# Output projections whose last steps run by halves of the token tiles, and the sums behind the norms reordered, in a two-layer trunk on one core

## The chip, the cores and the metric

The kernel runs on one core of a Trainium2 chip. The metric is the device time of one execution in microseconds (us), as a median over runs. The core's engines are called PE (TensorE, matrix products and transpositions), DVE (VectorE), ACT (ScalarE), POOL (GpSimd) and SP (the queue from which the transfers are issued). Each works through its own list of instructions in order, and they meet at semaphores.

## The reference

The input is 1024 tokens of 1024 numbers. There are two layers, a gated linear attention and a chunked gMLP, each followed by a SwiGLU network, all in float32. In front of each of the four parts stands a root-mean-square norm, and one more at the end:

```python
def rms_norm(x, g):
    xf = x.astype(jnp.float32)
    y = xf * lax.rsqrt(jnp.mean(xf * xf, axis=-1, keepdims=True) + EPS)
    return y.astype(x.dtype) * g
...
def swiglu(h, w_gate, w_up, w_down):
    return (jax.nn.silu(h @ w_gate) * (h @ w_up)) @ w_down
...
    return o.reshape(B, S, H * dv) @ w_out          # gla_mixer
...
    return (u * sv.reshape(B, S, E)) @ w_out        # gmlp_mixer
```

The output of each part is added to the residual, of which the next norm is taken. The four matrix products that end the parts (two with `w_out`, two with `w_down`) are the output projections.

## The kernel before, in words

After the attention's chunks the program is a list of phases: ao (output projection of the attention), f0 (gate and up products of the first SwiGLU), d0 (its down projection), v and gu (the gMLP's input products), go (its output projection), f1, d1 (second SwiGLU). ao, d0, go and d1 are D phases, f0 and f1 U phases.

**Products.** Each float32 product is three products of rounded parts (high by high, high by low, low by high), three matmuls at L610 to L612. The high parts are made by ACT (weights at L674, the other operand at L692), the low parts by POOL (weights, L678) and DVE (the other operand, `cut_stationary_lo`, L696). Each matrix product is done by a Winograd scheme: the operands are cut into quarters, and seven products of quarters or of sums of quarters (S1 to S4 of the one, T sums of the other) give the result. `ORDER` is the order of the seven; product 6 is added in PSUM onto the bank that holds product 1, product 5 onto the same, product 4 onto product 7.

**Steps.** A D phase has 7 products of `pairs` steps (4 in ao, 11 in d0 and d1, 12 in go). A step is 4 token tiles times 3 matmuls of 512 columns. At the start of step g ACT cuts the weights of step g+5 and the other operand of step g+5 (it waits until step g-1 is finished), POOL and DVE cut their low parts.

**Adds.** When a product is finished, DVE adds its four banks to the residual rows in `r_all` (`add`, L1755, semaphore `added`). In `d_phase` of DVE this stands at the first step of the next product, behind that step's cut for products 1, 2, 6, 3 and 5, and ahead of it for product 7. The left half of the lower rows gets the last product's four adds in `head`.

**Norms.** ACT squares and sums a row of residual tiles (`square`), DVE scales it in place (`apply`, L1725 and L1730) once the residual has been stored to HBM (`r_stored`). Tiles 0 to 3 are normed during the D phase, tiles 4 to 7 in `head`. The next phase then needs sums of the normed quarters: sum1 and sum3 on POOL (L1189, L1194), sum2 and sum4 on DVE (L1743, L1750), each per tile, where sum2 needs sum1 and sum4 needs sum2. Each quarter or sum is turned by PE (`turn_op`, L2408, four transpositions a turn; 8 turns in the D phase and 20 in the next), rounded by ACT (`turned_hi`, L1408), and its low part is made by DVE (`turned_lo`, L1737). Products 6, 3, 5, 7 and 4 of the next phase wait for the turned sums. A U phase has two steps a product, v has four.

## Time and profile before

| what | value |
|---|---|
| median of 3 runs | 2666.89 us (2665.75 to 2667.17) |
| the profiled execution, its own time | 2664.3 us |
| its span, first to last instruction | 2662.5 us |
| PE busy | 2551.1 us, 96% |
| DVE, POOL, ACT busy | 1719.2, 1289.1, 1105.9 us |
| mean granted clock of PE | 0.984 of full |

The engines' busy times say that PE sets the time and that some 111 us of the span are its idle time. Idle time of another engine costs nothing by itself. Stretches with a lower granted clock lengthen PE's work without showing as idle.

### The profile page before, as it was taken

What the parts mean: (1) busy time and instruction counts of PE and PEld (TensorE: products, weight loads), DVE (VectorE), ACT (ScalarE), POOL (GpSimd) and SP (SyncE); (2) the same over time, 40 slices, a digit from 0 to 9 for tenths busy, and PEclk for the clock granted to TensorE, in tenths of its full rate; (3) what the DMA queues carried; (4) which work ended last, traced back from release to release, by engine and by line L of the source; (5) the groups of instructions that cost most, each with busy time, mean ns of one, the idle gap of its engine ahead of it and who ended that gap; (6) DMA issues with size and microseconds to landing.
All of it is one profiled execution on the core that took longest, in us unless ns stands there. A gap on an engine that the chain in (4) does not pass through costs nothing.

```text
span 2662.5 us, 33617 instructions
## 1 busy us (share of the span) xinstructions
PE 2551.1 (96%) x11752; PEld 2107.8 (79%) x11752; DVE 1719.2 (65%) x2197; ACT 1105.9 (42%) x1952; POOL 1289.1 (48%) x989
## 2 busy tenths in 40 slices
PE   7999999879999999998999999989997999999998
PEld 6787888668888888887888788878886888888886
DVE  4224657767777865566666798856566787556556
ACT  4124766443333344454333333334444333334444
POOL 2134445445555555445666454535444555555543
PEclk9999999889999999999999999999998999999999
DMA  5673225215666648654887355477632566425864
GB/s 191 218 257 117 77 82 197 95 52 198 213 216 213 216 143 307 194 194 132 292 299 244 127 165 177 159 281 242 212 124 80 190 214 223 136 80 185 277 191 143
DMA packets 305517, 489.30 MB, mean 184 GB/s; under 512 B 32274, under 2 KB 128147, under 8 KB 305364
## 3 DMA queue, kind: packets, MB, share of 16 engines
q1 hardware_dynamic: 305364, 487.32, 55.0%
q8 instruction: 89, 1.46, 0.2%
q14 instruction: 64, 0.52, 0.1%
HBM read 326.15 MB, written 152.70 MB: 180 GB/s over the span
## 4 chain that ended last, share of the span: by engine, by line
PE 81%; DVE 8%; ACT 4%; issue 3%; DMA 2%; POOL 1%; SPq 1%; DVEq 0%; ACTq 0%
PE ps L610 26%; PE ps L611 25%; PE ps L612 25%; DVE vn L2128 1%; PE ps L2408 1%; PE ps L2336 1%; DVE r_all L1755 1%; DVE s_ring L696 1%; DVE r_all L2099 1%; PE ps L2379 1%; DVE r_all L1730 1%; ACT ring_hi L674 1%; DVE r_all L1889 0%; PE ps L2386 0%; DMA stage<-in_a_w_in 0%
## 5 line engine op out<-in xcount | busy, mean ns | idle before, releaser
L678 POOL TENSOR_TENSOR ring_lo<-stg,ring_hi 128x512 fp32r<-128x512 f32 x682 | 968.7, 1422 | 992.0 <-ACT ring_hi L674 991.6
L674 ACT ACTIVATE ring_hi<-stg 128x512 fp32r<-128x512 f32 x682 | 430.4, 631 | 1109.5 <-PE ps L612 1043.3
L610 PE MATMUL ps<-xh_all,ring_hi 128*128 128x512 f32 x1568 | 617.1, 394 | 15.9 <-DVE r_all L2099 15.7
L611 PE MATMUL ps<-xl_all,ring_hi 128*128 128x512 f32 x1568 | 613.4, 391 | 0.0
L612 PE MATMUL ps<-xh_all,ring_lo 128*128 128x512 f32 x1568 | 612.9, 391 | 0.0
L696 DVE TENSOR_TENSOR s_ring<-s_stage,s_ring 128x512 fp32r<-128x512 f32 x242 | 304.2, 1270 | 233.8 <-ACT s_ring L692 233.4
L610 PE MATMUL ps<-ring_hi,s_ring 128*128 128x512 f32 x1064 | 418.8, 394 | 18.1 <-DVE r_all L1755 10.6
L611 PE MATMUL ps<-ring_lo,s_ring 128*128 128x512 f32 x1064 | 416.6, 392 | 0.0
L612 PE MATMUL ps<-ring_hi,s_ring 128*128 128x512 f32 x1064 | 416.4, 391 | 0.0
L610 PEld LDWEIGHTS ps<-xh_all,ring_hi 128*128 128x128 f32 x1568 | 296.4, 189 | 79.8 <-issue 19.0
L612 PEld LDWEIGHTS ps<-xh_all,ring_lo 128*128 128x128 f32 x1568 | 296.5, 189 | 62.3
L611 PEld LDWEIGHTS ps<-xl_all,ring_hi 128*128 128x128 f32 x1568 | 296.6, 189 | 60.8 <-issue 0.2
L610 PEld LDWEIGHTS ps<-ring_hi,s_ring 128*128 128x128 f32 x1064 | 201.5, 189 | 61.9 <-issue 13.6
L612 PEld LDWEIGHTS ps<-ring_hi,s_ring 128*128 128x128 f32 x1064 | 201.3, 189 | 42.3
L611 PEld LDWEIGHTS ps<-ring_lo,s_ring 128*128 128x128 f32 x1064 | 201.5, 189 | 41.5
L1910 DVE TENSOR_TENSOR r_all<-ps,r_all 128x512 f32<-128x512 f32 x132 | 90.5, 686 | 179.7 <-ACT r_all L1432 104.0
L692 ACT ACTIVATE s_ring<-s_stage 128x512 fp32r<-128x512 f32 x242 | 149.2, 618 | 1.5 <-DMA s_stage<-h_scratch 1.5
L610 PE MATMUL ps<-ring_hi,xh_all 128*128 128x512 f32 x336 | 132.4, 394 | 0.7 <-issue 0.7
L611 PE MATMUL ps<-ring_lo,xh_all 128*128 128x512 f32 x336 | 131.3, 391 | 0.0
L612 PE MATMUL ps<-ring_hi,xl_all 128*128 128x512 f32 x336 | 131.3, 391 | 0.0
L678 POOL TENSOR_TENSOR ring_lo<-n_all,ring_hi 128x512 fp32r<-128x512 f32 x60 | 88.7, 1478 | 79.3 <-ACT ring_hi L674 79.3
L605 POOL TENSOR_TENSOR w_lo_main<-stage,w_hi_main 128x512 fp32r<-128x512 f32 x36 | 47.7, 1345 | 106.8 <-ACT w_hi_main L599 106.7
(223 smaller groups left out, 3558.5 us busy)
## 6 DMA issues: line engine op xcount, KB each, us to landing
s_stage<-h_scratch SPq DMA_DIRECT2D x238, 256.0 KB, 3.1
stg<-t_scratch SPq DMA_DIRECT2D x200, 256.0 KB, 2.9
h_scratch<-r_all SPq DMA_DIRECT2D x34, 1024.0 KB, 5.1
h_scratch<-r_all SPq DMA_DIRECT2D x80, 256.0 KB, 3.1
stg<-in_w_ffn_gate SPq DMA_DIRECT2D x34, 512.0 KB, 4.2
stg<-in_w_ffn_up SPq DMA_DIRECT2D x34, 512.0 KB, 6.2
stg<-in_w_ffn_down SPq DMA_DIRECT2D x66, 256.0 KB, 3.6
t_scratch<-r_all SPq DMA_DIRECT2D x28, 512.0 KB, 3.0
```

The source lines that it names most:

```text
L605: nc.gpsimd.tensor_tensor(w_lo(at, BANK), stage[:, blocks.slot[b], :], f32(w_hi(at, BANK)), ALU.subtract).then_inc(w_lo_done, 1)
L610: pe.matmul(bank, s_hi, m_hi, start=first, stop=False, skip_group_check=more)
L611: pe.matmul(bank, s_hi, m_lo, start=False, stop=False, skip_group_check=more)
L612: return pe.matmul(bank, s_lo, m_hi, start=False, stop=last, skip_group_check=more)
L674: nc.scalar.activation(weight_slot(ring_hi, g), weights(g), ACT.Copy).then_inc(wh_done, 1)
L678: nc.gpsimd.tensor_tensor(weight_slot(ring_lo, g), weights(g), f32(weight_slot(ring_hi, g)), ALU.subtract).then_inc(wl_done, 1)
L692: nc.scalar.activation(s_slot(g, 0), stationary(g), ACT.Copy).then_inc(sh_done, 1)
L696: nc.vector.tensor_tensor(s_slot(g, 1), stationary(g), f32(s_slot(g, 0)), ALU.subtract).then_inc(sl_done, 1)
L1730: nc.vector.scalar_tensor_tensor(out=row(t), in0=row(t), scalar=stats[:, n + 1, 2, t:t + 1], in1=gain_bc[:, :], op0=ALU.mult, op1=ALU.mult ...
L1755: nc.vector.tensor_tensor(r_all[:, 2 * t + right, :], r_all[:, 2 * t + right, :], ps[:, bank, :], ALU.add).then_inc(added, 1)
L1910: nc.vector.tensor_tensor(tile_, ps[:, bank, :], other, ALU.add).then_inc(c_done, 1)
L2099: nc.vector.tensor_tensor(g_up(q, p), ps[:, bank, :], other, ALU.add).then_inc(c_done, 1)
```

## The change

The order of products in the D phases becomes that of v, (1, 2, 6, 5, 3, 7, 4): products 1, 6, 5 and 3 are now all added up in one set of banks, so that the four adds that took product 5 a second time fall away (28 adds a phase, not 32), and PE waits for the adds of each tile apart. The last steps of product 4 (6, in ao 4) run over tiles 0 and 1 first and then over tiles 2 and 3. `head` finishes tiles 4 and 5 of the residual in between. sum1 moves from POOL to DVE; the first two sums of the next U phase's weights move from DVE (`u_sums`) to POOL (`first_sums`). Turns stand at other steps and in other banks. In ao the adds stand ahead of the cuts, and three quarters of two of the sums of its operand are made in the last attention chunk (`ao_early`).

```diff
-ORDER_V = (1, 2, 6, 5, 3, 7, 4)
+ORDER_D = ORDER_V = (1, 2, 6, 5, 3, 7, 4)
...
+        U_TURNS = {1: (8, 9), 2: (10,), 3: (11, 12, 13), 4: (14, 15), 5: (16, 17), 6: (18, 19), 7: (20, 21), 8: (22, 23),
+                   9: (24, 25), 10: (26, 27)}
+        V_TURNS = {3: (8, 9), 4: (10,), 5: (11, 12), 6: (13, 14, 15), 9: (16, 17), 10: (18, 19), 13: (20, 21, 22, 23),
+                   14: (24, 25, 26, 27)}
+
+        def tail(name):
+
+            return min(SLOTS, steps.pairs[name])
...
+            def first_sums(name):
+
+                for w in range(2):
+                    up, down = u_top(0, w), u_bottom(0, w)
+                    pool.wait_ge(top_ld[0], panels_landed(name, 0))
+                    pool.wait_ge(bot_ld[0], panels_landed(name, 0))
+                    pool.wait_ge(wl_done, steps.base[name] + w + 1)
+                    nc.gpsimd.tensor_tensor(up[:, :, 0:P], up[:, :, P:2 * P], up[:, :, 0:P], ALU.subtract
+                                            ).then_inc(t_done, 1)
...
+                    if i - 7 * pairs + tail(name) == 1:
+                        if name == "ao":
+                            for r in range(2, 8):
+                                turned_hi(n, None, r)
+                        square(n, 4)
+                    if i - 7 * pairs + tail(name) == 2:
+                        square(n, 5)
                     cuts(base + i)
...
+            EARLY_Y = BANK - CH
+
+            def ao_early(j):
+
+                a11, a21 = y_t[:, 2 * j, 0:EARLY_Y], y_t[:, 2 * j, BANK:BANK + EARLY_Y]
+                a22 = y_t[:, 2 * j + 1, BANK:BANK + EARLY_Y]
+                dve.wait_ge(y_kept, 2 * (NC - 1))
+                nc.vector.tensor_tensor(s_stage[:, j, 0:EARLY_Y], a21, a22, ALU.add).then_inc(ao_summed, 1)
+                nc.vector.tensor_tensor(a21, a11, a21, ALU.subtract).then_inc(ao_summed, 1)
...
+                    if last and 3 <= n <= 6:
+                        ao_early(n - 3)
...
+                def normed_sums(i):
+                    apply(n, 4 + i)
+                    if kind is not None:
+                        sum1(n, i)
+                        sum2(n, kind, i)
 
                 last_add(0)
                 last_add(1)
-                apply(n, 4)
+                if name == "ao":
+                    for r in range(4, 8):
+                        turned_lo(n, None, r)
+                normed_sums(0)
+                normed_sums(1)
                 last_add(2)
-                apply(n, 5)
                 last_add(3)
                 if kind is not None:
-                    sum2(n, kind, 0)
-                apply(n, 6)
-                if kind is not None:
-                    sum2(n, kind, 1)
-                apply(n, 7)
+                    sum4(n, kind, 0)
+                    sum4(n, kind, 1)
+                normed_sums(2)
+                normed_sums(3)
...
+                    if j == 0 and k >= (2 if name == "ao" else 6):
+                        add_product(n, name, k)
                     if name == "ao" and 3 <= i < 3 + AP:
                         ao_sums(i - 3)
...
                     for b in s_cuts_at(g):
                         cut_stationary_lo(dve, b)
...
+                    if j == 0 and 1 <= k < (2 if name == "ao" else 6):
+                        add_product(n, name, k)
...
-                for k, q in enumerate(ORDER):
-                    first_bank = 0 if q in (1, 6, 5) else 4
-                    for j in range(pairs):
+                for k, q in enumerate(ORDER_D):
+                    first_bank = 0 if q in (1, 6, 5, 3) else 4
+                    places = [(j, range(4)) for j in range(pairs)]
+                    if q == 4:
+                        places = ([(j, range(4)) for j in range(whole)] + [(j, range(2)) for j in range(whole, pairs)]
+                                  + [(j, range(2, 4)) for j in range(whole, pairs)])
...
-                            if j == 0 and q == 4:
-                                pe.wait_ge(added, 32 * n + 24 + t + 1)
+                            if j == 0 and q in (6, 5, 3, 7, 4):
+
+                                pe.wait_ge(added, 28 * n + {6: 0, 5: 8, 3: 12, 7: 4, 4: 20}[q] + t + 1)
```

The first place is PE in d0, at the start of the fifth product (product 5 before, product 3 after). The operands are the cut weights (`ring_hi`, `ring_lo`) and the cut other operand (`s_ring`). Before:

```order
L610 MATMUL ps<-ring_hi,s_ring 128x512 [waits added,sl_done,wl_done]
L611 MATMUL ps<-ring_lo,s_ring 128x512
L612 MATMUL ps<-ring_hi,s_ring 128x512
L610 MATMUL ps<-ring_hi,s_ring 128x512
L611 MATMUL ps<-ring_lo,s_ring 128x512
```

And after:

```order
L619 MATMUL ps<-ring_hi,s_ring 128x512 [waits added,sl_done,wl_done]
L620 MATMUL ps<-ring_lo,s_ring 128x512
L621 MATMUL ps<-ring_hi,s_ring 128x512
L619 MATMUL ps<-ring_hi,s_ring 128x512 [waits added]
L620 MATMUL ps<-ring_lo,s_ring 128x512
```

Each tile now waits for an add of its own. By the diff's table the count that tile 0 waits for is that of the product just finished (12 + 1); before, the fifth product waited for the count 12, reached one product earlier.

The second place is DVE in d0 from the third to the sixth product, in the kernel after; the rows of `r_all<-r_all,ps` are the adds, those of `s_ring` the cuts, one a step.

```order
L1786 TENSOR_TENSOR r_all<-r_all,ps 128x512 [waits added,mm_done]
L705 TENSOR_TENSOR s_ring<-s_stage,s_ring 128x512 [waits sh_done] x11
L1786 TENSOR_TENSOR r_all<-r_all,ps 128x512 [waits bank_done,r_ld_1]
L1786 TENSOR_TENSOR r_all<-r_all,ps 128x512 [waits bank_done] x2
L1786 TENSOR_TENSOR r_all<-r_all,ps 128x512 [waits mm_done]
L705 TENSOR_TENSOR s_ring<-s_stage,s_ring 128x512 [waits sh_done] x11
L1786 TENSOR_TENSOR r_all<-r_all,ps 128x512 [waits bank_done] x3
```

Nothing moved here: the eleventh of the `x11` is the cut of the step at which the adds stand, and the adds are behind it, as before.

The third place is DVE at the end of d0 (`head`). Before:

```order
L1755 TENSOR_TENSOR r_all<-r_all,ps 128x512 [waits added,bank_done] x2
L1725 RECIPROCAL stats<-stats 128x1 [waits n_rooted]
L1730 SCALAR_TENSOR_TENSOR r_all<-r_all,stats,gain_bc 128x1024 [waits gain_ld,r_stored_0,n_inverted]
L1755 TENSOR_TENSOR r_all<-r_all,ps 128x512 [waits added,bank_done]
L1725 RECIPROCAL stats<-stats 128x1 [waits n_rooted]
L1730 SCALAR_TENSOR_TENSOR r_all<-r_all,stats,gain_bc 128x1024 [waits gain_ld,r_stored_1,n_inverted]
L1755 TENSOR_TENSOR r_all<-r_all,ps 128x512 [waits added,mm_done]
L1743 TENSOR_TENSOR stg<-n_all,r_all 128x512 [waits sum1_done]
```

And after:

```order
L1786 TENSOR_TENSOR r_all<-r_all,ps 128x512 [waits added,bank_done] x2
L1756 RECIPROCAL stats<-stats 128x1 [waits n_rooted]
L1761 SCALAR_TENSOR_TENSOR r_all<-r_all,stats,gain_bc 128x1024 [waits gain_ld,r_stored_0,n_inverted]
L1799 TENSOR_TENSOR n_all<-r_all 128x512 [waits n_normed]
L1774 TENSOR_TENSOR stg<-n_all,r_all 128x512 [waits sum1_done]
L1756 RECIPROCAL stats<-stats 128x1 [waits n_rooted]
L1761 SCALAR_TENSOR_TENSOR r_all<-r_all,stats,gain_bc 128x1024 [waits gain_ld,r_stored_1,n_inverted]
L1799 TENSOR_TENSOR n_all<-r_all 128x512 [waits n_normed]
L1774 TENSOR_TENSOR stg<-n_all,r_all 128x512 [waits sum1_done]
L1786 TENSOR_TENSOR r_all<-r_all,ps 128x512 [waits added,bank_done]
L1786 TENSOR_TENSOR r_all<-r_all,ps 128x512 [waits added,mm_done]
```

Both sums of a tile now follow its scaling on DVE itself (L1799 and L1774), and the last two adds stand behind the first two tiles' sums.

## Rows read from the trace of the kernel before

**Rows 1.** The page: busy time and share of the span of each engine

```profile
PE 2551.1 (96%) x11752; PEld 2107.8 (79%) x11752; DVE 1719.2 (65%) x2197; ACT 1105.9 (42%) x1952; POOL 1289.1 (48%) x989
```

**Rows 2.** Stretches: length, busy time of PE, PEld, DVE, ACT, POOL, clock, DMA

```profile
442.61:538.96 96.35, 85.64 (x378) 70.27 (x377) 76.91 (x97) 42.76 (x82) 38.71 (x29) 0.93 0.43 150
538.96:595.78 56.82, 42.36 (x201) 33.85 (x200) 32.76 (x45) 25.90 (x49) 25.14 (x18) 0.88 0.19 61
1077.35:1107.27 29.92, 29.92 (x134) 24.77 (x133) 16.61 (x16) 12.69 (x22) 14.22 (x11) 1.00 0.60 187
1137.19:1171.07 33.88, 33.65 (x166) 27.93 (x164) 29.84 (x36) 22.38 (x43) 16.04 (x11) 1.00 0.68 233
1201.11:1266.29 65.18, 55.71 (x273) 46.09 (x272) 42.81 (x55) 31.32 (x58) 35.34 (x24) 0.95 0.43 139
1991.08:2048.35 57.27, 43.78 (x202) 34.59 (x200) 34.23 (x44) 25.90 (x49) 25.29 (x18) 0.85 0.18 58
```

**Rows 3.** Timeline at the fourth product's start in d0, PE, ACT, DVE

```profile
1077.35 0.39 PE L610 MATMUL ps<-ring_hi,s_ring 128*128 128x512 f32 x1
...
1077.55 0.63 ACT L674 ACTIVATE ring_hi<-stg 128x512 fp32r<-128x512 f32 x1 [1.57 <-PE ps L612]
1078.08 0.62 ACT L692 ACTIVATE s_ring<-s_stage 128x512 fp32r<-128x512 f32 x1
...
1078.73 1.36 DVE L696 TENSOR_TENSOR s_ring<-s_stage,s_ring 128x512 fp32r<-128x512 f32 x1 [1.36 <-ACT s_ring L692]
1080.02 2.47 DVE L1755 TENSOR_TENSOR r_all<-r_all,ps 128x512 f32<-128x512 f32 x4
```

**Rows 4.** Timeline in ao: DVE and PE at the waits for adds

```profile
478.34 2.47 DVE L1755 TENSOR_TENSOR r_all<-r_all,ps 128x512 f32<-128x512 f32 x4
480.96 0.77 PE L610 MATMUL ps<-ring_hi,s_ring 128*128 128x512 f32 x1 [4.45 <-DVE r_all L1755]
...
522.82 2.47 DVE L1755 TENSOR_TENSOR r_all<-r_all,ps 128x512 f32<-128x512 f32 x4
523.64 0.77 PE L610 MATMUL ps<-ring_hi,s_ring 128*128 128x512 f32 x1 [4.60 <-DVE r_all L1755]
```

**Rows 5.** Idle time of PE, and the clock granted behind it (columns of rows 2)

```profile
1218.37 0.66 PE L2408 MATMUL ps<-ident,stg 128*128 128x128 f32 x4 [2.16 <-DVE stg L1743]
1474.78 0.77 PE L610 MATMUL ps<-xh_all,ring_hi 128*128 128x512 f32 x1 [4.21 <-DVE r_all L2099]
...
1218.79:1223.79 5.00, 3.45 (x19) 2.64 (x16) 4.30 (x3) 1.71 (x3) 5.00 (x4) 1.00 0.26 65
1474.78:1479.78 5.00, 5.00 (x13) 3.99 (x14) 0.38 (x2) 0.01 (x1) 0.00 (x0) 0.54 0.01 3
```

**Rows 6.** Timeline at the head of v: DVE sums beside POOL's

```profile
1204.52 1.28 DVE L1730 SCALAR_TENSOR_TENSOR r_all<-r_all,stats,gain_bc 128x1024 f32<-128x1024 f32 x1 [1.01 <-DMA resid_scratch<-r_all]
1221.18 6.77 DVE L1750 TENSOR_TENSOR r_all<-r_all,stg 128x512 f32<-128x512 f32 x4
1222.36 3.37 POOL L1194 TENSOR_TENSOR r_all<-r_all 128x512 f32<-128x512 f32 x2
```

**Rows 7.** Timeline at the head of f1: DVE, and PE's waits

```profile
2005.25 2.10 DVE L1730 SCALAR_TENSOR_TENSOR r_all<-r_all,stats,gain_bc 128x1024 f32<-128x1024 f32 x1
2009.76 0.67 DVE L1743 TENSOR_TENSOR stg<-n_all,r_all 128x512 f32<-128x512 f32 x1
...
2005.19 1.11 PE L2408 MATMUL ps<-ident,stg 128*128 128x128 f32 x4 [2.20 <-DVE stg L1743]
2023.04 1.08 PE L2408 MATMUL ps<-ident,r_all 128*128 128x128 f32 x4 [4.67 <-DVE xl_all L1737]
```

**Rows 8.** Timeline of the last attention chunk: PE's longest wait

```profile
436.33 1.13 PE L2336 MATMUL ps<-zbuf 128*128 128x128 f32 x8 [1.96 <-DVE zbuf L1680]
```

**Rows 9.** Timeline of the end: ACT and DVE

```profile
2650.85 1.06 ACT L1396 ACTIVATE junk<-r_all 128x1024 f32<-128x1024 f32 x1 [15.32 <-PE ps L612]
2658.17 1.28 DVE L1730 SCALAR_TENSOR_TENSOR r_all<-r_all,stats,gain_bc 128x1024 f32<-128x1024 f32 x1
```

More of the change, by code:

```diff
@@ L100, in d @@
         n = self.pairs[self.phase[g]]
-        return ORDER[self.place[g] // n], self.place[g] % n
+        return ORDER_D[self.place[g] // n], self.place[g] % n
     def v(self, g):
@@ L898, in load_resid, with store_resid @@
                     sp.dma_start(row(t), resid_d[t] if d else x_d[t]).then_inc(r_ld[t // 4], 16)
-            def store_resid(d, part):
-                for i in range(4):
-                    sp.wait_ge(added, 32 * d + (16, 24, 28)[part] + i + 1)
+            def store_resid(d, part, rows=range(4)):
+                for i in rows:
+                    sp.wait_ge(added, 28 * d + (16, 20, 24)[part] + i + 1)
                     target = (resid_d[i], resid_d[4 + i, :, half(1)], resid_d[4 + i, :, half(0)])[part]
@@ L1019, in _ @@
             store_resid(1, 1)
-            for g in range(v0, v0 + 11):
+            for g in range(v0, v0 + 6):
                 load_weights(g)
-            store_resid(1, 2)
+            store_resid(1, 2, (0, 1))
+            for g in range(v0 + 6, v0 + 11):
+                load_weights(g)
+            store_resid(1, 2, (2, 3))
             def store_v(n, part):
@@ L1222, in _ @@
                     cut_weights_lo(pool, g + AHEAD)
+                for u in ("f0", "f1"):
+                    if g + AHEAD == steps.base[u] + 1:
+                        first_sums(u)
                 if name in ("f0", "v", "f1"):
@@ L1583, in _ @@
             act.wait_ge(mm_done, steps.total)
-            for t in range(4, TT):
+            for t in range(6, TT):
                 square(3, t)
@@ L1793, in d_phase @@
                     k, j = i // pairs, i % pairs
[L1794 to L1797 removed]
+                    late = i - 5 * pairs
+                    if j == 0 and k >= (2 if name == "ao" else 6):
+                        add_product(n, name, k)
                     if name == "ao" and 3 <= i < 3 + AP:
                         ao_sums(i - 3)
[L1800 to L1801 removed]
+                    if name == "ao" and 4 + AP <= i < 4 + 2 * AP:
+                        ao_s4(i - 4 - AP)
@@ L1802, in d_phase @@
                     for b in s_cuts_at(g):
                         cut_stationary_lo(dve, b)
-                    if k == 1 and j == 0:
-                        dve.wait_ge(r_ld[0], 64 * (n + 1))
-                        for t in range(4):
-                            product_done(n, name, 0, t)
-                            add(n, t, 0, t)
-                    if k == 2 and j == 0:
-                        for t in range(4):
-                            product_done(n, name, 1, t)
-                            dve.wait_ge(added, 32 * n + t + 1)
-                            add(n, t, 0, 4 + t)
@@ L1828, in d_phase @@
-                    if k == 5 and j == 1:
-                        for t in range(4):
-                            add(n, 4 + t, 1, t)
-                        dve.wait_ge(added, 32 * n + 24)
-                    late = i - 5 * pairs
-                    if late in (2, 3):
-                        apply(n, 2 * late - 4)
-                        apply(n, 2 * late - 3)
+                    if j == 0 and 1 <= k < (2 if name == "ao" else 6):
+                        add_product(n, name, k)
+                    if name == "ao":
+                        if late == 2:
+                            for t in range(4):
+                                stored(n, t)
+                            apply(n, 0)
+                            apply(n, 1)
+                        if late == 4:
+                            apply(n, 2)
+                            apply(n, 3)
+                    elif late in (2, 3):
+                        for t in (2 * late - 4, 2 * late - 3):
+                            if n < 3:
+                                stored(n, t)
+                            apply(n, t)
@@ L2024, in v_phase @@
                         head(n, "V")
-                        sum2(n, "V", 2)
-                        sum2(n, "V", 3)
-                        for t in range(4):
-                            sum4(n, "V", t)
-                    if k == 0:
-                        for r in {4: (8,), 5: (9, 10), 6: (11, 12, 13), 7: (14, 15)}.get(j, ()):
+                        sum4(n, "V", 2)
+                        sum4(n, "V", 3)
+                    if k == 0 and j < 8:
+                        for r in V_TURNS.get(j - 1, ()):
                             turned_lo(n, "V", r)
@@ L2431, in d_phase @@
                             pe.wait_ge(y_kept, 2 * NC)
-                        for t in range(4):
+                        for t in tiles:
                             if j == 0 and q == 1 and t == 2 and name in ("d0", "d1"):
@@ L2451, in d_phase @@
                             turn_y(NC - 1)
-                        if name in X_TO and late in turn_at:
-                            t = turn_at.index(late)
+                        turn = []
+                        if name in X_TO and late in turn_at and 0 in tiles:
+                            turn = [turn_at.index(late)]
+                        if name == "ao" and q == 4 and 0 in tiles and j < 3:
+                            turn = [j + 1]
+                        for t in turn:
                             turn_op(n, None, 2 * t)
```

216 lines of the change are left out of this document (90 added, 126 removed).

## The prediction

> **What bounds the kernel now.** I read the page first, then PE's waits, then the stretches around each phase change, then the timelines there. The page says that PE is busy for 2551 of 2662.5 us [rows 1], so only PE's idle time and its slow stretches can be won. The stretches say where. A steady D phase takes 29.92 us for 11 steps without any idle time, 2.72 us a step (row 1077.35) [rows 2]. The stretch with the eight turns takes 33.88 us (row 1137.19) [rows 2], so a turn costs (33.88 - 29.92) / 8 = 0.49 us with a little idle time in it; I take 0.45. Taking from each boundary its steps and turns leaves what can be won:
> - head of f0: 56.82 - 10 x 2.72 - 20 x 0.45 = 20.6 us (row 538.96) [rows 2];
> - head of v: 65.18 - 16 x 2.72 - 9.0 = 12.6 us (row 1201.11) [rows 2];
> - head of f1: 57.27 - 27.2 - 9.0 = 21.1 us (row 1991.08) [rows 2];
> - ao: 96.35 - 28 x 2.72 - 9 x 0.45 = 16.1 us (8 turns and the last chunk's) (row 442.61) [rows 2].
>
> Part of each is idle time and part is work at the lower clock: the mean grant is 0.85 to 0.95 there. At the head of f1 PE waits for sum2 on DVE and then for a low part on DVE [rows 7]. In ao it waits for adds [rows 4].
>
> How the clock answers idle time: after 4.21 us idle the next 5 us ran at a mean grant of 0.54, that is at 1.2 GHz for nearly all of it, so some 2.3 us were lost on top; after 2.16 us idle the grant stayed at 1.00 (2.4 GHz) [rows 5]. I take 2.4 us a fall.
>
> **The change, part by part.** Plus is time added.
>
> *1. Products 5 and 3 on the bank just finished: +20.9 us.* In d0, go and d1 PE's fourth and fifth products now add onto banks that DVE has to read first, tile by tile. DVE does not come to these adds earlier than before. At the start of the fourth product of d0 PE begins at 1077.35; ACT, which waits for the same step's end, makes two cuts until 1078.70; DVE's cut waits for the second and runs from 1078.73 to 1080.09; the four adds take 2.47 us from 1080.02, so the first ends near 1080.70 [rows 3]. PE resumes 0.14 us after such an add ends: 522.82 + 0.68 to 523.64 [rows 4]. The step would start 1080.84 - 1077.35 = 3.49 us late. The other three tiles cost nothing, since the adds follow each other in 0.60 us and a tile's three matmuls take 0.68. Before, PE asked at these places for adds made a product earlier, so nothing waited. Nothing covers this: what stands behind PE's waiting matmul is PE's own list, and while it waits ACT, POOL and DVE finish the next step's cuts and stop too. Two places in each of three phases: 6 x 3.49 = 20.9 us. This is the firmest number here. Ao has its adds ahead of the cut and is item 3.
>
> *2. The clock behind these six waits: +12 us.* An idle time of 3.3 us between full stretches has no row; it lies between 2.16 (no fall) and 4.21 (a fall) [rows 5]. So 0 to 6 x 2.4 = 14.4. It is the nearer to 4.21, and behind transpositions the clock was low after a shorter idle time too: PE waited 2.20 us until 2005.19 in a head whose mean grant is 0.85 [rows 2, 7]. I take five of six falls.
>
> *3. Ao: +2 us.* `ao_early` puts eight operations of 384 columns into the last chunk, where PE waits for DVE already [rows 8]. A sum of 512 takes 0.67 us alone [rows 7], so eight of three quarters are 4.0 us at the least; beside POOL a sum takes 6.77 / 4 = 1.69 us [rows 6], so 8 x 1.4 = 11 at the most. POOL's work there is fixed, which speaks for the low end: +4.0. In exchange the two waits for adds (4.45 and 4.60 us, a fall behind each [rows 4]) shrink: the sums are shorter, but product 2's adds, four sum4s and eight cuts still stand ahead of the add that the fourth product needs, so the first goes to about 3.5 us. The second goes to about 1.6 us, and a new wait of about 3.4 follows it, since turn 4 needs bank 0, whose low part stands behind two scalings. Together about -2. Bounds for ao: -13 (all waits gone, +2.5 in the chunk) to +10.
>
> *4. Heads of f0, v, f1: -20 us.* The tail's first half ends h = 6 x 1.36 = 8.2 us before the phase does (5.4 in ao). Then DVE adds, waits for the store and runs one chain: four scalings and ten sums, with two adds between. The store sets its start: in v the first scaling began at 1204.52, after a DMA [rows 6]; PE had left d0 at 1201.11 [rows 2], tile 0's product was finished three tiles (2.0 us) earlier and its add takes 0.7, so the store took 4.7 us behind a queue of weight loads. I take 4 us. Alone, a scaling is 1.28 us and its reciprocal 0.16, a sum 0.60 to 0.67: 5.8 + 6.4 + 1.3 = 13.5 us. Beside a POOL that is never idle, a scaling takes 2.10 [rows 7] and a sum 1.69 [rows 6]: 9.0 + 16.9 + 1.3 = 27.2 us. So the fourth sum2 is there 17.5 to 31 us after the first half's end. PE asks for it at 8.2 + 4 x 2.72 + 3 x 0.45 = 20.4 us in f1, at 8.2 + 6 x 2.72 + 3 x 0.45 = 25.9 in v, and at 17.7 in f0 (where DVE has four low parts in addition, 2.4 us).
>
> POOL is busy then: in the second half steps end every 1.36 us, and each lets a weight cut of 1.3 us go; in f1 the four `first_sums` stand between them, so nine operations are queued at once, then two more cuts and sum3s. I count 13 for the chain's 14. So f1 is near the slow end: waits of about 8 at turns 10 and 11, 2.5 for the low part behind them, two falls (4.8) = 15.5 of 21.1. In f0 the `first_sums` run before the chain begins: 8.5 us of waits and two falls, 13 of 20.6. In v there are none, PE asks late, and a wait for the bank of turn 12 stays: about 5.6 of 12.6. Gains 5.6 + 7.6 + 7.0 = 20. Bounds: 0 in f0 and f1 and 3 in v, to 19, 19 and 12.
>
> The Trainium skill (SBUF — State Buffer, section "Who interferes with whom") says that a DVE instruction with two SBUF inputs and a GpSimd instruction that reads SBUF exclude each other for a whole instruction. By it a pair would cost the sum of both, about 1.25 + 0.60 = 1.85 us, not the 1.69 of the row, which adds 1.6 us to each of three chains and speaks against sums moved to DVE beside a loaded POOL.
>
> *5. The end: -4.1 us.* Before, the first square began 0.2 us after PE's end (2650.85) and the last scaling ended at 2659.45 [rows 9], 8.8 us after PE. After it only two tiles are left: square 1.06 + 0.19 + 0.29, twice, then a reciprocal and a scaling, 4.7 us. The stores behind them stay.
>
> The four adds fewer a phase are DVE time that nobody waits for: 0.
>
> **Sum.** 20.9 + 12 + 2 - 20 - 4.1 = +10.8 us. The profiled execution took 2664.3 us with a span of 2662.5; the median is 2.6 us above it. 2666.9 + 10.8 = 2677.7.
>
> **Rivals.**
> - *The heads' waits vanish.* If DVE's chain runs at its durations alone, f0, v and f1 win 18, 18 and 12 in place of 20 together: 2677.7 - 28 = 2650. For it: POOL's queue is short at times, and every wait of PE also starves POOL. Against it: 6.77 us for four sums [rows 6]. Chance 0.18.
> - *The clock does not fall behind waits of 3.3 us.* Then item 2 is 0: 2666. Chance 0.13.
> - *The new waits do not exist*, because something lets the adds go ahead of the cut or covers them: items 1 and 2 away, 2645. Against it is the order after and the timeline [rows 3]. Chance 0.04.
> - *Heads at the slow end.* The chain takes 27 us or more in all three, the new wait in ao costs a fall more, and every one of the six waits is followed by a fall: 2693. It is the case beyond my own; the chain's 14 port-sharing operations decide it. Chance 0.15.
> - My forecast, 2668 to 2690: chance 0.50.
>
> **Numbers.** A measurement of this kernel tells 0.2%, 5.3 us, from no change. Faster by more takes the first rival and the third: 0.20. Within 0.2%: most of the second: 0.11. Slower: 0.69. The range that leaves out 2 in 10 runs from 2645 to 2702; the forecast's own is 2668 to 2690.
>
> **What would show it.** In the profile after, the waits of PE for DVE's add of the residual should be the longest group: six of 3.3 to 3.5 us in d0, go and d1 at the first step of the fourth and fifth products, with the matmuls behind them at 1.2 GHz. The heads should still have waits before L2436, for sum2, of 3 to 8 us in f1 and less in v. The last scaling should end 4.7 us after PE's last matmul. I would be wrong if POOL and DVE do not slow each other in the heads, or if the six waits leave the clock at 2.4 GHz.

## The result and the profile after

| | before | after |
|---|---|---|
| median of 20 runs each | 2666.2 us (2663.2 to 2669.9) | 2670.9 us (2665.4 to 2675.9) |
| ratio, 95% interval | | 1.0018 [1.0012, 1.0024] |
| profiled execution (span) | 2664.3 (2662.5) us | 2671.5 (2669.7) us |

The change costs 4.7 us: slower, but by less than the 0.2% that counts as a difference here. The forecast was 2677.7 us, 6.8 above. The two profiled executions differ by 7.2 us, since before's lay 1.9 under its median and after's 0.6 over its own; each term below is compared with these 7.2, and with medians where an experiment gives one.

The page of after, as in [rows 1]. PE's busy time is only 1.9 us more, though the change adds slow stretches in the D phases: it takes others away in the heads, as the rows below show. DVE has 18.3 us more.

```profile
PE 2553.0 (96%) x11752; PEld 2106.6 (79%) x11752; DVE 1737.5 (65%) x2193; ACT 1106.3 (41%) x1952; POOL 1299.5 (49%) x985
```

The longest groups of PE's waits after (what it waited for; total us, times, longest).

```profile
PE ps L619 <- DVE r_all L1786: 28.4, 11, 5.8
...
PE ps L2436 <- DVE stg L1774: 6.6, 3, 3.0
PE ps L2436 <- issue: 6.6, 2, 6.1
PE ps L2436 <- DVE xl_all L1768: 6.5, 4, 3.4
```

The waits for the residual's adds (L1786) are now the longest group. Six of the eleven are the forecast ones. The timeline around the fourth product's start in d0, and the start rows of two of the others, the fifth product in d0 and the fourth in d1:

```profile
1071.81 1.34 DVE L705 TENSOR_TENSOR s_ring<-s_stage,s_ring 128x512 fp32r<-128x512 f32 x1 [1.35 <-ACT s_ring L701]
1073.07 2.47 DVE L1786 TENSOR_TENSOR r_all<-r_all,ps 128x512 f32<-128x512 f32 x4
1073.89 0.47 PE L619 MATMUL ps<-ring_hi,s_ring 128*128 128x512 f32 x1 [3.30 <-DVE r_all L1786]
...
1107.36 0.77 PE L619 MATMUL ps<-ring_hi,s_ring 128*128 128x512 f32 x1 [3.30 <-DVE r_all L1786]
...
2533.26 0.70 PE L619 MATMUL ps<-ring_hi,s_ring 128*128 128x512 f32 x1 [3.30 <-DVE r_all L1786]
```

It is the picture of [rows 3]: the cut of the step, the adds behind it, and PE 0.14 us after the first one's end. Before, PE ran through. At all six places PE is idle for 3.30 us, and the step starts 3.46 us late (PE counts as busy for the first 0.16). The clock behind the two in d0 and the one before go's fifth product, in stretches of 5 us (columns as in [rows 2], the clock is the third number from the end):

```profile
1073.90:1078.90 5.00, 5.00 (x22) 4.17 (x23) 2.46 (x4) 1.16 (x2) 1.29 (x1) 1.00 0.28 98
1107.36:1112.36 5.00, 5.00 (x12) 3.94 (x13) 1.64 (x3) 0.00 (x0) 0.00 (x0) 0.50 0.29 99
1894.00:1899.00 5.00, 5.00 (x15) 3.98 (x16) 1.62 (x3) 0.45 (x1) 0.00 (x0) 0.66 0.27 92
```

The first wait leaves the clock at 2.4 GHz; behind three it is 1.2 GHz for all 5 us (0.50), behind two for most of them (0.66). The steps behind the five are 2.94, 2.88, 1.62, 1.69 and 2.87 us longer than 2.72, together 12.0.

The same heads as in [rows 2] (f0, v, f1):

```profile
541.12:597.90 56.78, 47.94 (x241) 39.01 (x240) 45.32 (x57) 27.58 (x50) 28.52 (x19) 0.97 0.18 57
...
1203.71:1269.00 65.29, 61.26 (x303) 50.85 (x302) 49.55 (x62) 29.53 (x54) 37.69 (x25) 0.97 0.47 155
1998.46:2055.50 57.04, 46.98 (x233) 37.79 (x232) 45.90 (x52) 27.68 (x50) 35.79 (x23) 0.94 0.15 51
```

In about the same length PE did 241, 303 and 233 of its recorded matmuls instead of 201, 273 and 202, and the granted clock rose from 0.88, 0.95 and 0.85. DVE is busy for 80% of each U head instead of 58 and 60%. The longest wait left in the U heads is in f1. Its row names no releaser, but DVE's third sum2, which this turn reads, ends 0.10 us before it:

```profile
2012.57 1.63 DVE L1774 TENSOR_TENSOR stg<-n_all,r_all 128x512 f32<-128x512 f32 x1
2014.30 1.08 PE L2436 MATMUL ps<-ident,stg 128*128 128x128 f32 x4 [6.07 <-issue]
```

The end, beside [rows 9]:

```profile
2661.39 1.37 DVE L1786 TENSOR_TENSOR r_all<-r_all,ps 128x512 f32<-128x512 f32 x2 [3.05 <-PE ps L621]
2663.74 0.16 DVE L1756 RECIPROCAL stats<-stats 128x1 f32<-128x1 f32 x1 [0.98 <-ACT stats L1417]
2663.94 1.28 DVE L1761 SCALAR_TENSOR_TENSOR r_all<-r_all,stats,gain_bc 128x1024 f32<-128x1024 f32 x1
2665.14 0.15 DVE L1756 RECIPROCAL stats<-stats 128x1 f32<-128x1 f32 x1
2665.33 1.28 DVE L1761 SCALAR_TENSOR_TENSOR r_all<-r_all,stats,gain_bc 128x1024 f32<-128x1024 f32 x1
```

A phase's excess is its time beyond 2.722 us a step, with its turns in it; only differences of it are used. Sorted by phase, the 7.2 us are: last chunk +5.1, ao -2.9, f0 -9.1, d0 +9.5, v -6.6, gu -0.5, go +11.9, f1 -7.5, d1 with the end +7.3 (its last step and what follows -4.2).

One execution does not fix a phase to better than 1 to 2.5 us. In the kernels of the experiments that leave a phase's code alone, f0's excess is 20.4 us or 21.9 (after, e1 and e4 against e2 and e10), v's is 15.0 or 16.1 (after and e4 against e1 and e2) and without halves 16.7 or 19.2 (e3 against e9), and the attention chunks end anywhere from 442.6 to 445.5 us in before and its variants and from 446.5 to 449.0 in after and those with its early sums. Only f1 repeats, 22.4 in after, e1, e2 and e4.

### The profile page after: what moved, and what is told of

The parts are those of the page before. It is cut to its first block, busy times and chain, and to the rows that moved or that the text cites. A ratio compares the mean times of both kernels' runs of the same rounds, so it can differ in the third digit from the quotient of the medians.

```text
span 2669.7 us, 33623 instructions
## 1 busy us (share of the span) xinstructions
PE 2553.0 (96%) x11752; PEld 2106.6 (79%) x11752; DVE 1737.5 (65%) x2193; ACT 1106.3 (41%) x1952; POOL 1299.5 (49%) x985
## 4 chain that ended last, share of the span: by engine, by line
PE 80%; DVE 9%; issue 3%; ACT 3%; DMA 2%; POOL 1%; SPq 1%; DVEq 0%; ACTq 0%; POOLq 0%
PE ps L619 25%; PE ps L620 25%; PE ps L621 25%; DVE vn L2156 1%; PE ps L2436 1%; DVE s_ring L705 1%; PE ps L2364 1%; DVE r_all L1761 1%; POOL ring_lo L687 1%; DVE r_all L1786 1%; DVE r_all L2127 1%; DVE r_all L1942 0%; PE ps L2407 0%; DMA stage<-in_a_w_in 0%; DVE n_all L1799 0%
## 5 line engine op out<-in xcount | busy, mean ns | idle before, releaser
L687 POOL TENSOR_TENSOR ring_lo<-stg,ring_hi 128x512 fp32r<-128x512 f32 x682 | 981.5, 1442 | 990.7 <-ACT ring_hi L683 990.3
L619 PE MATMUL ps<-xh_all,ring_hi 128*128 128x512 f32 x1568 | 614.9, 392 | 20.5 <-DVE r_all L2127 15.8
L705 DVE TENSOR_TENSOR s_ring<-s_stage,s_ring 128x512 fp32r<-128x512 f32 x242 | 311.3, 1300 | 268.8 <-ACT s_ring L701 268.5
```

Of the source, the lines that this page charges most:

```text
L619: pe.matmul(bank, s_hi, m_hi, start=first, stop=False, skip_group_check=more)
L687: nc.gpsimd.tensor_tensor(weight_slot(ring_lo, g), weights(g), f32(weight_slot(ring_hi, g)), ALU.subtract).then_inc(wl_done, 1)
L705: nc.vector.tensor_tensor(s_slot(g, 1), stationary(g), f32(s_slot(g, 0)), ALU.subtract).then_inc(sl_done, 1)
```

## The experiments

Times are medians; in brackets is the ratio to the runs of the kernel before on the same chip, with its 95% interval. After's median is 2670.9 throughout; before's lay between 2665.9 and 2666.6 in these comparisons. The intervals reach 2 to 4 us to each side, so 3 us between two experiments are not clear of noise.

### The six waits

**e1: the adds ahead of the cut.** In d0, go and d1, in `d_phase` on DVE:

```diff
-                    if j == 0 and k >= (2 if name == "ao" else 6):
+                    if j == 0 and (k >= 2 if name == "ao" else k in (3, 4, 6)):
                         add_product(n, name, k)
...
-                    if j == 0 and 1 <= k < (2 if name == "ao" else 6):
+                    if j == 0 and (k == 1 if name == "ao" else k in (1, 2, 5)):
                         add_product(n, name, k)
```

> The changed kernel with one part undone in effect: in d0, go and d1 the four adds of products 6 and 5 stand ahead of the step's cut on DVE, not behind it. Theory (the six waits of 3.46 us and the falls of the clock behind them are the whole price of the change): a wait of about 0.85 us is left at each of the six places (the cut of the step before ends with that step, the add takes 0.68 and PE resumes 0.14 later), and no fall. Time 2670.9 - 6 x 2.6 - 12 = 2643. Rival (the clock falls seldom there in an average execution, the profiled one had five by chance): 2670.9 - 15.6 - 4 = 2651. Rival (the waits are hidden in the span, since something else would be late anyway): 2665 or more.

Measured: 2643.9 us (0.9917 [0.9903, 0.9930]). Each of the six steps starts 0.77 us late, and no slow step is left behind any. Of the 27.0 us under after, 6 x 2.69 = 16.1 are waits; the other 10.9 fit the 12.0 of slow steps above.

**e2: the adds a step earlier still.** They stand ahead of the cut of the last step of the product before, so DVE has them in hand when the bank is done:

```diff
+                    if name != "ao" and j == pairs - 1 and k + 1 in (3, 4):
+                        add_product(n, name, k + 1)
-                    if j == 0 and k >= (2 if name == "ao" else 6):
+                    if j == 0 and (k >= 2 if name == "ao" else k in (6,)):
                         add_product(n, name, k)
...
-                    if j == 0 and 1 <= k < (2 if name == "ao" else 6):
+                    if j == 0 and (k == 1 if name == "ao" else k in (1, 2, 5)):
                         add_product(n, name, k)
```

> As the one before, but the same four adds stand one step earlier, ahead of the cut at the last step of the product that they read. DVE then waits for the banks as they are finished, and its cut is some 2 us late, of five steps' lead. Theory: the waits for adds at these six places are gone (0 to 0.1 us each): 5 us less than with the adds ahead of the cut, 2638. Rival (a cut that is late by 2 us is missed, or the adds slow the steps): the waits for s_ring appear instead, and the time is that of the other kernel or more, 2643 to 2650.

Measured: 2639.3 us (0.9897 [0.9882, 0.9912]). DVE in d0, at the place of the rows above:

```profile
1068.09 1.36 DVE L705 TENSOR_TENSOR s_ring<-s_stage,s_ring 128x512 fp32r<-128x512 f32 x1 [1.36 <-ACT s_ring L701]
1070.37 2.66 DVE L1786 TENSOR_TENSOR r_all<-r_all,ps 128x512 f32<-128x512 f32 x4 [0.92 <-PE ps L621]
1072.94 0.69 DVE L705 TENSOR_TENSOR s_ring<-s_stage,s_ring 128x512 fp32r<-128x512 f32 x1
```

DVE waits 0.92 us for PE instead of the reverse, and d0's first five products run without any idle time. The waits and the clock behind them cost 31.6 us in all, where items 1 and 2 of the forecast had 32.9; without them the change is a gain of 26.9 us on before. This is the fastest kernel of the study.

### The halves and the sums behind the norms

**e3: no halves** (`tail` returns 0, and the squares of tiles 4 and 5 go back behind the last step; ao's high parts keep their step).

> The changed kernel without its first part: the last steps of product 4 run over all four tiles, and ACT squares tiles 4 and 5 with tiles 6 and 7 at the first step of the next phase. All else stays. Theory (the chain on DVE of some 29 us sets the heads, and the halves start it earlier by the time of the second half): the chain starts 6 to 7 us later in f1 and v and 4 later in f0, the end takes 4.2 us more: 2670.9 + 6.5 + 4 + 4 + 4.2, and v has slack for 3 of its 6.5: about 2691. Rival (the halves win nothing but the end, the heads' gain comes from the order of the sums): 2675.

Measured: 2679.7 us (1.0056 [1.0042, 1.0070]), 8.8 over after, nearer to the rival. The end is 5.0 us longer, v 1.7; f1 is 0.5 shorter, f0 0.6 longer, ao 2.0 shorter. (Its profiled execution lay 2.8 us under its median; the phases are of that one.) So the halves pay at the end and in v (1.7 here, 4.2 in e9 below, which has no halves either), and in the U heads nothing. What takes the head start back can be read in DVE's rows at f1's head. With halves (after), the first sums of the chain:

```profile
1992.67 2.33 DVE L1761 SCALAR_TENSOR_TENSOR r_all<-r_all,stats,gain_bc 128x1024 f32<-128x1024 f32 x1 [0.46 <-DMA resid_scratch<-r_all]
1995.03 1.66 DVE L1799 TENSOR_TENSOR n_all<-r_all 128x512 f32<-128x512 f32 x1
1996.73 1.67 DVE L1774 TENSOR_TENSOR stg<-n_all,r_all 128x512 f32<-128x512 f32 x1
...
2018.12 1.67 DVE L1774 TENSOR_TENSOR stg<-n_all,r_all 128x512 f32<-128x512 f32 x1
```

And without (f1 starts at 2000.68, after's at 1998.46):

```profile
2003.11 1.28 DVE L1757 SCALAR_TENSOR_TENSOR r_all<-r_all,stats,gain_bc 128x1024 f32<-128x1024 f32 x1
2004.42 0.69 DVE L1795 TENSOR_TENSOR n_all<-r_all 128x512 f32<-128x512 f32 x1
2005.15 0.69 DVE L1770 TENSOR_TENSOR stg<-n_all,r_all 128x512 f32<-128x512 f32 x1
...
2019.90 1.64 DVE L1770 TENSOR_TENSOR stg<-n_all,r_all 128x512 f32<-128x512 f32 x1
```

The chain starts 8.2 us earlier against the phase's start (-5.8 instead of +2.4), and its last sum2 starts 0.5 us *later* (+19.7 instead of +19.2; before the change it was +18.7). With halves no step ends for 8 us, then all end 1.36 us apart, and their cuts come at once on POOL, beside the chain:

```profile
1992.62 1.30 POOL L687 TENSOR_TENSOR ring_lo<-stg,ring_hi 128x512 fp32r<-128x512 f32 x1 [8.28 <-ACT ring_hi L683]
1994.51 1.64 POOL L687 TENSOR_TENSOR ring_lo<-stg,ring_hi 128x512 fp32r<-128x512 f32 x1 [0.59 <-ACT ring_hi L683]
1996.11 1.74 POOL L1216 TENSOR_TENSOR stg<-stg 128x512 f32<-128x512 f32 x1
...
2003.43 6.34 POOL L687 TENSOR_TENSOR ring_lo<-stg,ring_hi 128x512 fp32r<-128x512 f32 x4
```

**e8: small first sums.** To see whether POOL's work sets DVE's durations, its `first_sums` run on 8 of each block of 128 columns (32 of 512; the rest is left out):

```diff
-    nc.gpsimd.tensor_tensor(up[:, :, 0:P], up[:, :, P:2 * P], up[:, :, 0:P], ALU.subtract
+    nc.gpsimd.tensor_tensor(up[:, :, 0:8], up[:, :, P:P + 8], up[:, :, 0:8], ALU.subtract
...
-    nc.gpsimd.tensor_tensor(t2_tile(w), down[:, :, P:2 * P], up[:, :, 0:P], ALU.subtract
+    nc.gpsimd.tensor_tensor(t2_tile(w)[:, :, 0:8], down[:, :, P:P + 8], up[:, :, 0:8], ALU.subtract
```

> The changed kernel, but GpSimd's four first sums of f0 and of f1 are made on 32 of their 512 columns (the other columns are left out, so f0's and f1's weights' sums are incomplete): GpSimd is then idle for some 6 us more in each of the two heads. Theory: VectorE's sums take 1.66 us instead of 1.2 because GpSimd's run beside them; some four of the chain's operations go back to 1.2, and the waits in steps 2 and 3 shrink by 1.5 to 2 us in each head: 2667 to 2668 us, with shorter means for the chain's operations in the profile. Rival: VectorE's durations don't depend on what GpSimd does: 2670 to 2671 us, the operations as before.

Measured: 2666.6 us (0.9999 [0.9990, 1.0008]), 4.3 under after; f1's excess falls from 22.4 to 18.6. F0's goes from 20.4 to 21.9, which e2 and e10 show too with f0's code as in after, so no effect of these sums is seen there; they stand ahead of the chain. In f1, DVE's same operations with POOL on the narrow ones:

```profile
1996.75 1.66 DVE L1799 TENSOR_TENSOR n_all<-r_all 128x512 f32<-128x512 f32 x1
1998.45 0.69 DVE L1774 TENSOR_TENSOR stg<-n_all,r_all 128x512 f32<-128x512 f32 x1
...
1999.25 1.29 DVE L1761 SCALAR_TENSOR_TENSOR r_all<-r_all,stats,gain_bc 128x1024 f32<-128x1024 f32 x1
2000.58 0.69 DVE L1799 TENSOR_TENSOR n_all<-r_all 128x512 f32<-128x512 f32 x1
```

A sum takes 0.69 us instead of 1.66 and a scaling 1.29 instead of 2.12 (the expectation had 1.2 for a sum without POOL); PE's wait for the third sum2 goes from 6.07 to 2.77 us.

**e9: no halves and small first sums** (both edits).

> The kernel without halves (every step of the last product runs for all four tiles, 2679.7 us), and with GpSimd's four first sums of f0 and f1 made on 32 of their 512 columns (the others are left out). Theory: without halves steps end every 2.72 us again, so GpSimd makes the first sums before VectorE's chain begins (in f1 they ran from 1991.95 to 1997.2 us and the chain's first norm began at 2003.11), and making them small gains nothing: 2678 to 2680 us, f1's excess 21 to 22 as without halves. With halves the same edit gained 4.3 us. Rival: the first sums cost GpSimd's time as such, wherever they stand, and the edit gains 3 to 4 us here too: 2676 us.

Measured: 2680.9 us (1.0054 [1.0040, 1.0067]), 1.2 over e3, so the edit that gained 4.3 us with halves gains nothing without them: POOL does the first sums before the chain begins. But f1's excess was 24.7, 2.8 over e3's, where I had expected no change. POOL's next cuts then fall differently against DVE's operations: the sum1 behind the third scaling takes 1.82 us instead of 0.69, and the fourth scaling starts 1.1 us later. But in v, where this edit changes nothing, the fourth scaling starts 1.2 us later too and the excess is 2.4 over e3's. So the kernel without halves takes either course, and the 2.8 need not come from the edit.

**e10: e2 with three steps in halves instead of six** in d0, go and d1 (`return 4 if name == "ao" else 3`).

> The adds of products 6 and 5 a step early (the kernel of 2639.3 us), and in d0, go and d1 three steps run in halves instead of six (ao's four stay). Theory: a longer hold starts VectorE's chain earlier, but all weight cuts of the steps held back then come at once beside it, which makes the chain longer by what the head start gave: with three steps the start is 4.1 us later and the chain 3 to 4 us shorter, f1's and f0's excess within 1 us of theirs: 2637 to 2641 us. Rival: the head start counts and the chain's length doesn't depend on it: 4.1 us more in v, f1 and at f0's place nothing, 2646 to 2648 us.

Measured: 2642.3 us (0.9910 [0.9894, 0.9925]), 3.0 over e2: v +1.0, the end +1.0, f1 -0.7, f0 the same. The test is f1: its first scaling starts 6.1 us later against the phase's start (+0.3 instead of -5.8; DVE had to wait 2.47 us for the store as well), its fourth 0.7 us earlier (+15.1 instead of +15.8), and the phase is no longer for it. F0 tests nothing, since ao keeps its four steps, and the 1.0 of v is no more than v varies by itself. The median lies 1.3 us outside the range given.

**e6: S1 back on POOL.** `sum1` as before on POOL, one in each of steps 0 to 3; on DVE the differences follow both adds. S3 moves with it, to steps 4 and 5; e11 below shows that S3's place alone makes no difference.

> The changed kernel, but with the four sums behind the norms that it moved from GpSimd to VectorE (S1) back on GpSimd in all three heads, one in each of steps 0 to 3; VectorE then does both norms, both adds, and the differences (S2) behind. Theory: GpSimd is all but full there (in f1's head it is idle 0.6 us of the first 28), its sum stands behind two or more operations of 1.6 to 2.3 us, and VectorE waits for it: about 3 us more in each head, 2678 to 2682 us. Rival: VectorE's chain is the bound, and four operations of 1.66 us fewer in it make each head 3 to 5 us shorter: 2657 to 2662 us.

Measured: 2677.4 us (1.0043 [1.0030, 1.0057]), 6.5 over after: f0 +1.3, v +2.3, f1 +3.1; of these only f1's, and a part of v's, is beyond what the phase varies. So with the halves in place, S1 belongs on DVE. What moving the first weight sums to POOL does was not tested by itself. DVE waits for POOL's sum, which stands behind the first sums and the weight cuts released together; in before, where steps end one at a time, its waits for S1 in f1 were 0.59 and 2.49 us:

```profile
2002.10 1.37 DVE L1794 TENSOR_TENSOR r_all<-r_all,ps 128x512 f32<-128x512 f32 x2 [0.74 <-PE ps L621]
2012.66 1.74 DVE L1782 TENSOR_TENSOR stg<-n_all,r_all 128x512 f32<-128x512 f32 x1 [9.20 <-POOL n_all L1201]
```

**e5: the S4 sums behind the last norm** in f0 and f1, turns 12 and 13 a step later (`3: (11,), 4: (12, 13, 14, 15)`). **e7: e2 with the same.**

> The changed kernel, but with the two S4 sums of f0's and f1's heads behind the last norm instead of between the second and the third (they stand there for turns 12 and 13, which move one step back). Theory: each of the two waits in step 2 and step 3 of f0 and f1 is for VectorE's chain, in order of program, so f1's wait of 6.1 us ends 3.5 us earlier (the two sums took 3.52 us) and f0's step 2 and 3 lose 2 to 3 us: 2664 to 2665 us, 6.3 us under the changed kernel, and f1's excess goes from 22.4 to 19. Rival: these waits are for the store to DRAM that the norm waits for, or for GpSimd's cuts, which the order on VectorE doesn't change: 2670 to 2671 us.

> The adds of products 6 and 5 made at the last step of the product before they are wanted (as in the kernel that took 2639 us), and the S4 sums behind the last norm in f0 and f1. If the two gains stand in different places they add: 2639.3 less what the S4 order alone gives (6.3 by the theory), 2633. If the S4 order gives nothing, 2639.

Measured: 2673.8 us (1.0034 [1.0023, 1.0045]) and 2641.1 (0.9905 [0.9890, 0.9920]): no gain, against the theory. In f1 the wait before turn 10 shrank by 2.1 us only, because the third norm now had to wait for its square and its store (0.94 and 0.63 us), and step 4, which wants the S4 parts, was 2.5 us longer (excess 3.35 instead of 0.90). DVE has the same work to do ahead of step 4 in either order.

**e4: no early sums** (`ao_early` away, `ao_sums` on whole tiles).

> The changed kernel without the sums in the last attention chunk: ao's sums are made whole in ao. Theory (in the last chunk they cost what PE waits there, 5.1 us, and in ao they save about as much before the fourth product): 2668 to 2672, with ao starting 5 us earlier and the wait at its fourth product longer by 4 to 6 us. Rival (they pay): 2676 or more. Rival (they are pure loss): 2666.

Measured: 2671.2 us (1.0019 [1.0010, 1.0028]): no difference. Ao starts 3.4 us earlier and waits 3.3 us longer at its fourth product (9.07 us instead of 5.82).

### What made f0 and f1 shorter

The halves did not, and for S1's place e6 shows 3.1 of f1's 7.5 us, with halves. Three parts of the change were tried next: the place of POOL's S3 sums, the banks of the turns, and the table of turns per step.

**e11: after with S3 late** (two in step 5, two in step 6). **e12: before with S3 early** (steps 3 and 4).

> The changed kernel, with GpSimd's four S3 sums in the heads of f0 and f1 back where they stood before, two in step 5 and two in step 6, instead of steps 0, 1, 3 and 4. Before, TensorE's longest waits in these heads (5.13 and 4.67 us, in step 4) were for a low part behind ScalarE's high part, and ScalarE stood at a copy that waited for these sums. Theory: the gain in f0 and f1 is that this wait went, not the halves; with the sums late the high parts of turns 14 and 15 stand behind the same copy, TensorE waits 3 to 5 us in step 5 or 6 in each, less 1 us that VectorE's chain wins with GpSimd emptier: 2677 to 2681 us. Rival: the halves make the gain, the sums' place does not matter, or their going from the chain's side helps: 2668 to 2671 us.

> The kernel before, with one edit: GpSimd's S3 sums in f0 and f1 two steps earlier (steps 3 and 4 instead of 5 and 6). Theory: the wait of 5.13 us in f0 and 4.67 us in f1, with the lower clock behind it, goes, and the two sums beside VectorE's last S2 cost 1 to 2 us: 2654 to 2658 us. Rival: these waits are for VectorE's own queue: 2666 us or a little more.

Measured: 2671.4 us (1.0023 [1.0014, 1.0032]) and 2665.8 (0.9998 [0.9989, 1.0007]). Neither makes a difference in the time. In e12 the wait at turn 15 of f1 falls from 4.67 [rows 7] to 2.92 us, but step 3 is 1.0 us longer and other waits come up. So this theory fell too.

**e13: before with the new banks** alone, and **e14: after with the old ones**:

```diff
-        U_BANKS = (4, 5, 6, 7) + (6, 7) * 8
+        U_BANKS = (4, 5, 6, 7) * 2 + (6, 7) * 6
```

> The kernel before, with one line of the change alone: the PSUM banks of the U heads' turns (turns 12 to 15 in banks 4 to 7 instead of 6, 7, 6, 7). Turn 15 then waits for the low part of turn 11 instead of that of turn 13, which was done 9 us earlier. Theory: the wait of 5.13 and 4.67 us goes, some 2 us come back at turn 16 and step 6, which need low parts that still stand behind the copy: 2656 to 2661 us. Rival: the wait only moves to the next step, 2664 to 2666 us.

> The changed kernel with the old banks for the U heads' turns (6, 7, 6, 7 for turns 12 to 15). Turn 13 then waits in step 3 for the low part of turn 11, and turns 14 and 15 for those of 12 and 13, which come in time now that the S3 sums are early. Theory: 1 to 2 us in each of f0 and f1: 2673 to 2675 us. Rival: the banks are what the heads won, 5 us or more in each: 2681 us or more.

Measured: 2661.0 us (0.9979 [0.9970, 0.9988]) and 2674.3 (1.0028 [1.0018, 1.0039]): one line is worth 4.9 us on before. Its loss costs 3.4 on after, where the two intervals just overlap. Turn 15 used bank 7 behind turn 13, whose low part was late; now it follows turn 11. PE's waits in f1's head under e13, which has no 4.67 any more:

```profile
2023.83 0.63 PE L2408 MATMUL ps<-ident,n_all 128*128 128x128 f32 x4 [1.68 <-DVE xl_all L1737]
...
2031.97 0.63 PE L2408 MATMUL ps<-ident,r_all 128*128 128x128 f32 x4 [1.15 <-DVE xl_all L1737]
2041.49 0.63 PE L2408 MATMUL ps<-ident,r_all 128*128 128x128 f32 x4 [1.64 <-DVE xl_all L1737]
```

**e15: before with the new banks and the table.** On PE (and ACT and DVE to match):

```diff
-                                for r in {2: (8,), 3: (9, 10, 11, 12), 4: (13, 14, 15), 5: (16, 17), 6: (18, 19, 20),
-                                          7: (21, 22), 8: (23, 24, 25), 9: (26, 27)}.get(2 * k + w, ()):
+                                for r in {2: (8,), 3: (9, 10, 11, 12), 4: (13, 14, 15), 5: (16, 17), 6: (18, 19),
+                                          7: (20, 21), 8: (22, 23), 9: (24, 25), 10: (26, 27)}.get(2 * k + w, ()):
```

> The kernel before with two parts of the change alone: the new banks of the U heads' turns, and from step 6 two turns in each step (as after) instead of three in some. The banks alone took 2661 us; f0's and f1's excess from step 4 on is then still 16 us each, against 9 after the change, with waits of 1.15 and 1.64 us at third turns of steps 6 and 8, which want a bank whose low part has just been asked for. Theory: those waits go, 2.8 us in each of f0 and f1: 2655 to 2657 us. Rival: the rest is from the order on VectorE (all of the chain ahead of the low parts), and the table gives nothing: 2660 to 2661 us.

Measured: 2657.1 us (0.9964 [0.9950, 0.9978]), 9.2 under before: f0 -5.3, f1 -3.9, and the waits of 1.15 and 1.64 at third turns are gone. A third turn in a step wants one of two banks whose low part was only just asked for. These two tables are 9.2 of the 16.6 us that f0 and f1 won. The rest shows between e15 and e3, the change without halves: 3.2 us in f0 and 4.0 in f1. They differ in the place of S1, S3 and the first weight sums, in the turns of steps 1 to 5 and in DVE's order; e11 and e12 rule out S3, and the others were not told apart.

## Why the prediction came out as it did

**Items 1 and 2 (+20.9 and +12): right.** Six waits of 3.46 us instead of 3.49, and slow steps behind five of the six, 12.0 us. e1 and e2 show the price in medians, 31.6. That it was five of six was a guess between two rows and came out by luck; the sum is steadier than the single falls, some 11 us behind the six in e3 and 13 in e5.

**Item 3 (+2): right in its sum, partly by luck.** The chunk +5.1 instead of +4, ao -2.9 instead of -2. Of the 5.1 e4 gives 3.4 to the early sums; the rest is within what the chunks vary. The first wait for adds was 5.82 us, not 3.5; the second 0.64, not 1.6; the new one 2.16, not 3.4: the three misses cancel to 0.1. e4 shows that the early sums by themselves are worth nothing.

**Item 4 (-20): the step that failed.** The gains of 5.6, 7.6 and 7.0 us for f1, f0 and v were 7.5, 9.1 and 6.6, together 23.2. (By its own terms the forecast for f1 is 8 + 2.5 + 4.8 = 15.3, not 15.5.) In the U heads the clock is the term that was mis-sized: two falls in each, 4.8 us, where the trace has one in each. In f1 the granted clock is about 0.51 from 2011.0 to 2017.5 and full before and behind, in f0 0.52 from 560.3 to 563.6. PE was busy for 3.2 and 2.8 us of these, so the lower clock cost 1.6 and 1.4 us. Before, there were two such stretches in each head, with 12.6 and 9.2 us of PE's work in them. The waits were nearer: in f1, where I expected about 8 at turns 10 and 11 and 2.5 behind them, they were 6.07, 0.51 and 1.64 us. Without the turns' 9 us f1 keeps 13.4 us instead of 15.5 and f0 11.4 instead of 13.

The mechanism was named wrongly too. I derived the heads from the halves' head start. The chain's length was right (from the first half's end to the last sum2 29.5 us, inside 17.5 to 31 and near its slow end), but the start it gained is just what POOL's bunched cuts take back in the U heads: taking the halves away costs f0 and f1 nothing (e3), a start 6.1 us later costs f1 nothing (e10), and DVE's operations are short where POOL's are (e8). The gain in f0 and f1 comes from the banks and the table, 9.2 us (e13, e15); the other 7 are not told apart between S1 on DVE (3.1 us in f1 by e6, with halves), the first weight sums and the earlier turns. In v the halves do pay. I had put no price on the banks or the table; their gain stood hidden in the before side of my subtraction.

**Item 5 (-4.1): right,** -4.2 in the trace; e3's end gives 5.0 back.

**The sum.** In the profiled pair it is 20.8 + 12.0 + 2.2 - 23.2 - 4.2 = 7.6 us against 7.2, so nothing large is missing. From +10.8 to +7.2 is the heads (3.2) and small things. The medians differ by only 4.7, and e2 splits that: items 1 and 2 are 31.6 instead of 32.9, and everything else is -26.9 instead of -22.1. So of the 6.1 us missed, 4.8 lie in items 3 to 5, and by the trace above all in the heads. That the pair shows 2.5 us more than the medians fits the attention chunks, which ended at 442.6 us in before's profiled execution and at 444.1 to 445.5 in those of its variants. The median of 3 runs that I started from lay 0.7 above that of 20, which makes 6.8. Why after's runs are spread over 10.5 us and before's over 6.7 was not tested; after has five waits behind which the clock falls, one behind which it did not, and steps of 1.6 or 2.9 us behind them.

Of the rivals, vanishing head waits did not come (e8 shows the piece of it that POOL holds), the clock did fall, the six new waits were there, and the slow end did not come in all three.

## What to carry to other kernels

When a product is accumulated onto the bank just finished, queue the add that reads this bank so that its engine stands ready for it: queueing 24 adds one step earlier was worth 31.6 us here, more than the 26.9 of all the rest of the change. A head start for a chain on one engine was worth nothing in f0 and f1, because the work held back for it was released all at once beside the chain; look at what the delayed steps' ends trigger. And when the gain of a change with several tables is forecast, price each table by the wait whose releaser it changes, by name, before pricing the large restructuring.

## What the runs showed of the hardware

Waits of PE of the same 3.30 us, between the same full stretches, were followed by three different outcomes in after: no fall, about 1.65 us lost, about 2.9 us lost. Which of them comes at a place changed between kernels that are alike there: behind d0's first such wait after had no slow step, e5 one of 1.42 us and e3 one of 1.70. So the cost of such a wait has a spread of almost 3 us.

A DVE sum with two operands in SBUF took 0.69 us where POOL was idle (e3) and 1.63 to 1.67 with POOL beside it, and POOL's 1.29 became 1.6 to 2.3. In f1's head of after DVE started its sums some 1.7 us apart. The Trainium skill (SBUF — State Buffer, section "Who interferes with whom") has the two exclude each other; worked out from the durations (0.60 and about 1.25 us from start to start) that would be an estimate of 1.85 us for a pair. The trace agrees in direction, and its pair is 0.15 us shorter.
